# Gate logits behind the last gates, the pool half transposed ahead, a weight split ahead of the constants, the output in two stores

### Which function is being tuned?

```python
h = layer_norm(concat([meta, x]), ln_in_g, ln_in_b)
proj = einsum("btd,de->bte", h, w_in)                  # xr 1024 | gate_r 1024 | xp 512 | g_logits 2048
xc = causal_depthwise_conv4(xr) + conv_b
r, i = sigmoid(xc_blocks @ w_rg + b_rg), sigmoid(xc_blocks @ w_ig + b_ig)    # 4 blocks of 256
log_a = 8.0 * r * log_sigmoid(lru_L);  a = exp(log_a)
hs = scan(a, sqrt(-expm1(2 * log_a)) * i * xc)         # h_t = a_t h_(t-1) + b_t
y_a = (hs * gelu(gate_r)) @ w_proj_a
y_b = (pool_means(xp) @ pool_w * pool_scale) @ w_proj_b
gates = sigmoid(g_logits)
merged = gates[:D] * y_a + gates[D:] * y_b
h = layer_norm(ALPHA * h + merged @ w_out, ln1_g, ln1_b)
ids, wts = peer_retrieve(h, w_q, sub_keys)             # 8 heads x 16 of 16384 experts per token
ffn = sum_e(wts_e * gelu(expert_u[e] . h) * expert_v[e])
out = layer_norm(ALPHA * h + ffn, ln2_g, ln2_b)[:, 16:]
```

### What does the change do?

- `GLA_FILL` and `GLB_FILL` get a sixth fill: fill 4 keeps `glb` tiles 4 and 5, and the new fill 5, `glb` tiles 6 and 7, is multiplied after `gates_of(3)`, ahead of `yb`. In the stream `rnn` 11 comes ahead of these two tiles.
- The identity matmuls of `thb` (all four, on a semaphore `thb_ready`) come after the last `ya` product and ahead of those of `tha`; the four of `tha` follow in two pairs.
- On VectorE `weight_low(4)` runs ahead of `lru_constants` and no longer behind `conv(2)`; and `recurrence(2)` runs behind `xc_low(7)`, ahead of `recurrence(3)`, and no longer ahead of `conv(7)`.
- The store is two DMAs, one for each half of the columns, each of 64 partitions.

```diff
--- before.py
+++ after.py
@@ -73,8 +73,8 @@
 HEAD_COLS = 2 * P
 
 
-GLA_FILL = (2, 3, 5, C, C)
-GLB_FILL = (0, 0, 0, 4, C)
+GLA_FILL = (2, 3, 5, C, C, C)
+GLB_FILL = (0, 0, 0, 4, 6, C)
 
 RETRIEVE_AT = {6 + TOPK * rd: rd + 1 for rd in range(ROUNDS - 1)}
 
@@ -91,7 +91,7 @@
 STREAM = ([("gr", 0), ("gr", 1), ("rnn", 0), ("gr", 2), ("rnn", 1)] + [("gr", k) for k in range(3, C)]
           + logits(0) + logits(1) + [("rnn", m) for m in range(2, 5)] + [("xp", k) for k in range(C // 2)] + logits(2)
           + [("rnn", m) for m in range(5, 8)] + logits(3) + [("rnn", m) for m in range(8, 11)] + logits(4)
-          + [("rnn", 11)]
+          + [("rnn", 11)] + logits(5)
           + [("yb", k) for k in range(POOL_GROUPS)] + [("ya", k) for k in range(C)]
           + [(f"q{n}", k) for n in range(len(PIECES)) for k in range(len(PIECES[n]) * C // 2)])
 POS = {name: i for i, name in enumerate(STREAM)}
@@ -273,7 +273,8 @@
             sem(s) for s in ("ri_done", "ri_evac", "gi_done", "a2_done", "mm_done", "mult_done", "ya_ready"))
         pooled_ready, xp_ready, poolt_done, poolt_ready, mixt_done, mixt_ready = (
             sem(s) for s in ("pooled_ready", "xp_ready", "poolt_done", "poolt_ready", "mixt_done", "mixt_ready"))
-        mrg_ready, mgt_done, mgt_act, mgt_dve = (sem(s) for s in ("mrg_ready", "mgt_done", "mgt_act", "mgt_dve"))
+        thb_ready, mrg_ready, mgt_done, mgt_act, mgt_dve = (
+            sem(s) for s in ("thb_ready", "mrg_ready", "mgt_done", "mgt_act", "mgt_dve"))
         pst_ready, pst_done, nvar_ready, nsd_ready, h1_ready = (
             sem(s) for s in ("pst_ready", "pst_done", "nvar_ready", "nsd_ready", "h1_ready"))
         h1t_done, h1t_act, h1t_dve, q_done, q_ready, qt_done, qt_ready, s_ready = (
@@ -351,8 +352,10 @@
                 sp.dma_start(constant[:, :], source_d).then_inc(const_in, 16)
             stream(STREAM[POS[("xp", 0)]:])
             sp.wait_ge(out_ready, 2)
-            sp.dma_start(out_d.rearrange("t (h d) -> h t d", h=2), final[:, :]).then_inc(out_stored, 16)
-            sp.wait_ge(out_stored, 16)
+            for half in range(2):
+                sp.dma_start(out_d[:, half * HD:(half + 1) * HD], final[half * OWN:(half + 1) * OWN, :])\
+                    .then_inc(out_stored, 16)
+            sp.wait_ge(out_stored, 32)
 
         @block.gpsimd
         def _(pool):
@@ -439,19 +442,14 @@
                                                    tile_rows(t)[:, c * P:(c + 1) * P], ident[0:rows, 0:rows])
                     last.then_inc(tr_done, 1)
 
-            def square_transposes(banks, src, done, at=0, squares=HD // P, per_bank=2, ready=None, first=None):
+            def square_transposes(banks, src, done, at=0, squares=HD // P, per_bank=2, ready=None):
 
                 for b in range(0, squares, per_bank):
                     if ready is not None:
                         pe.wait_ge(ready, b // per_bank + 1)
                     for j in range(b, min(b + per_bank, squares)):
                         out = ps[:, banks[j // per_bank], j % per_bank * P:(j % per_bank + 1) * P]
-                        cols = slice(at + j * P, at + (j + 1) * P)
-                        if first is None:
-                            last = nc.tensor.transpose(out, src[:, cols], ident[:, :])
-                        else:
-                            mm(out, first[:, cols], ident[:, :], start=True, stop=False)
-                            last = mm(out, src[:, cols], ident[:, :], start=False, stop=True)
+                        last = nc.tensor.transpose(out, src[:, at + j * P:at + (j + 1) * P], ident[:, :])
                     last.then_inc(done, 1)
 
             def keep_warm(times, bank):
@@ -558,6 +556,7 @@
             gates_of(2)
             logits_of(4)
             gates_of(3)
+            logits_of(5)
             pe.wait_ge(mixt_ready, POOL_GROUPS)
             own_product("yb", range(POOL_GROUPS), YB_BANK, lambda g: mixt[:, g, :], POOL_GROUPS)
 
@@ -568,10 +567,20 @@
                 mm(ps[half * OWN:(half + 1) * OWN, O_BANK, (k % 4) * P:(k % 4 + 1) * P],
                    own_rows(k), alpha_ident[:, :], start=k % 4 == 0, stop=False)
 
+            def merged_out(j):
+                return ps[:, MGT_BANK[j // 2], j % 2 * P:(j % 2 + 1) * P]
+
             for c in range(C):
                 pe.wait_ge(ya_ready, c + 1)
                 own_product("ya", range(c, c + 1), YA_BANK, lambda k: yat[:, k, :], C)
-            square_transposes(MGT_BANK, tha, mgt_done, ready=mrg_ready, first=thb)
+            pe.wait_ge(thb_ready, 1)
+            for j in range(HD // P):
+                mm(merged_out(j), thb[:, j * P:(j + 1) * P], ident[:, :], start=j % 2 == 0, stop=False)
+            for b in range(2):
+                pe.wait_ge(mrg_ready, b + 1)
+                for j in (2 * b, 2 * b + 1):
+                    last = mm(merged_out(j), tha[:, j * P:(j + 1) * P], ident[:, :], start=False, stop=j % 2 == 1)
+                last.then_inc(mgt_done, 1)
 
             def chunk_of(t):
 
@@ -1047,10 +1056,12 @@
             conv(1)
             xc_low(0)
             xc_low(1)
+            weight_low(4)
             lru_constants()
             for n in range(2):
                 conv(2 * n + 2)
-                weight_low(3 * n + 4)
+                if n:
+                    weight_low(3 * n + 4)
                 conv(2 * n + 3)
                 weight_low(3 * n + 5)
                 for c in (2 * n, 2 * n + 1):
@@ -1064,11 +1075,11 @@
             recurrence(1)
             conv(6)
             weight_low(10)
-            recurrence(2)
             conv(7)
             weight_low(11)
             xc_low(6)
             xc_low(7)
+            recurrence(2)
             recurrence(3)
             for n in (2, 3):
                 for c in (2 * n, 2 * n + 1):
@@ -1081,7 +1092,7 @@
 
             dve.wait_ge(th_ready, 2)
             dve.wait_ge(*multiplied("yb"))
-            ch.done(V.scalar_tensor_tensor(thb[:, :], thb[:, :], 1.0, ps[:, YB_BANK, :], ALU.add, ALU.mult))
+            V.scalar_tensor_tensor(thb[:, :], thb[:, :], 1.0, ps[:, YB_BANK, :], ALU.add, ALU.mult).then_inc(thb_ready, 1)
             dve.wait_ge(*multiplied("ya"))
             for half in range(2):
                 cols = slice(half * QUARTERS, (half + 1) * QUARTERS)
```

### Where does the old version spend its time?

The page is one execution under the profiler, slowest core; times in us unless marked ns, Lnnn a source line. Parts: engine busy times, 40 slices in busy tenths (PEclk is TensorE's granted clock), DMA queues, the critical chain, the costliest instruction groups (busy, mean ns, idle before and its releaser), DMA issues.

```text
span 383.6 us, 4053 instructions; the slowest of 8 cores (375.3 to 383.6 us)
## 1 busy us (share of the span) xinstructions
PE 266.6 (70%) x1387; PEld 141.0 (37%) x1387; DVE 241.7 (63%) x602; ACT 115.4 (30%) x246; POOL 83.4 (22%) x84
## 2 busy tenths in 40 slices
PE   3889988999999979886608366265662456666850
PEld 3457878895997434643101000010010110001420
DVE  3898996466796751381898454994448954444461
ACT  1739434748869810104211000310001200000020
POOL 0000000000040100251405344144343164434000
PEclk9989998999999969998957755576556575555995
DMA  7999995883989999959999999999999999999920
GB/s 189 329 331 313 336 320 214 232 258 95 296 271 313 282 280 355 298 167 296 335 342 342 339 343 345 343 338 317 338 340 338 342 340 342 349 346 319 339 119 27
DMA packets 22423, 112.75 MB, mean 294 GB/s; under 512 B 2930, under 2 KB 3186, under 8 KB 14082
## 3 DMA queue, kind: packets, MB, share of 16 engines
q0 software_dynamic: 11008, 73.93, 57.6%
q1 hardware_dynamic: 11106, 38.45, 31.8%
q10 hardware_dynamic: 288, 0.11, 0.1%
HBM read 111.70 MB, written 0.26 MB: 292 GB/s over the span
## 4 chain that ended last, share of the span: by engine, by line
DMA 34%; PE 32%; DVE 21%; issue 6%; ACT 3%; POOL 1%; SPq 0%; DVEq 0%
DMA uv<-uv_d,idx 33%; PE ps L409 12%; PE ps L402 5%; PE ps L404 5%; PE ps L403 5%; DVE X L1004 2%; DMA htok<-xs_d 2%; PE ps L438 1%; DVE M L1034 1%; POOL uv L386 1%; DVE wlo L903 1%; PE ps L611 1%; PE ps L539 1%; DVE diag L1234 1%; DVE X L1032 1%
## 5 line engine op out<-in xcount | busy, mean ns | idle before, releaser
L409 PE MATMUL ps<-uv,diag 128*64 128x512 f32 x256 | 99.3, 882 | 83.3 <-DVE diag L1234 82.8
L1227 DVE CUSTOM_DVE_ANT_0 junk<-h1dup,uv 128x1024 f32<-128x1024 f32 x64 | 78.5, 1226 | 66.0 <-DMA uv<-uv_d,idx 65.7
L386 POOL DMA_INDIRECT uv<-uv_d,idx x63 | 73.0, 1159 | 119.3 <-PE ps L409 105.7
L409 PEld LDWEIGHTS ps<-uv,diag 128*64 128x64 f32 x256 | 17.4, 178 | 161.7 <-DVE diag L1234 158.2
L872 ACT ACTIVATE gz<-z 128x1 f32<-128x1 f32 x64 | 13.0, 203 | 148.0 <-DVE z L1227 148.0
L402 PE MATMUL ps<-ht_hi,whi 128*128 128x256 f32 (+1 forms) x128 | 37.8, 295 | 1.5 <-DVE ht_lo L911 1.5
L404 PE MATMUL ps<-ht_hi,wlo 128*128 128x256 f32 (+1 forms) x128 | 37.2, 291 | 0.0
L403 PE MATMUL ps<-ht_lo,whi 128*128 128x256 f32 (+1 forms) x128 | 37.0, 289 | 0.0
L363 POOL DMA_DIRECT2D wo<-wo_d x8 | 4.5, 574 | 108.1 <-PE ps L404 108.1
L402 PEld LDWEIGHTS ps<-ht_hi,whi 128*128 128x128 f32 x128 | 24.9, 194 | 4.8 <-issue 2.4
L403 PEld LDWEIGHTS ps<-ht_lo,whi 128*128 128x128 f32 x128 | 24.9, 195 | 0.0
(11 more groups left out here) (177 smaller groups left out, 370.5 us busy)
## 6 DMA issues: line engine op xcount, KB each, us to landing
ring<-wgl_d SPq DMA_DIRECT2D x16, 512.0 KB, 18.9
ring<-wq_d SPq DMA_DIRECT2D x16, 512.0 KB, 21.2
ring<-wrnn_d SPq DMA_DIRECT2D x12, 512.0 KB, 14.7
ring<-wgr_d SPq DMA_DIRECT2D x8, 512.0 KB, 15.0
ring<-wpa_d SPq DMA_DIRECT2D x8, 512.0 KB, 8.8
wo<-wo_d POOLq DMA_DIRECT2D x8, 512.0 KB, 11.2
ring<-wxp_d SPq DMA_DIRECT2D x4, 512.0 KB, 15.4
ring<-wpb_d SPq DMA_DIRECT2D x4, 512.0 KB, 5.5
```

What stands on the lines that cost most here:

```text
L386: G.indirect_dma_start(uv[:, j % BUFS, :], None, uv_d, bass.IndirectOffsetOnAxis(ap=idx[:, j:j + 1], axis=0))\
L409: last = mm(ps[half * OWN:(half + 1) * OWN, bank, :], stationary, tile[:, half * HD:(half + 1) * HD], start=start, stop=stop)
L1227: V.tensor_tensor_reduce(junk[:, :], h1dup[:, :], uv[:, j % BUFS, 0:D], 1.0, 0.0, ALU.mult, ALU.add, z[:, j:j + 1]).then_inc(z_ready, 1)
```

### How fast was the old version?

| | |
|---|---|
| median of 3 runs | 386.01 us |
| profiled execution | 385.45 us |
| its span, slowest core (3) | 383.6 us |
| spans of cores 0 to 7 | 383.4, 376.9, 378.7, 383.6, 383.0, 378.8, 375.3, 383.0 us |
| mean granted TensorE clock, cores 0 to 7 | 0.752, 0.783, 0.794, 0.787, 0.779, 0.789, 0.778, 0.755 |
| busy: TensorE, VectorE, ScalarE, GpSimd | 266.6, 241.7, 115.4, 83.4 us |
| DMA: moved, mean rate | 112.75 MB, 294 GB/s |

### What did the forecast say?

Core 3 sets the time, losing it at the first gates, the mixer's end and the store, with gathers of fixed length. 2.8 + 1.5 + 0.3 + 2.6 + 0.7 + 5.0 = 12.9 us off 386.0: 373.0 us, range 371 to 377, narrower 371.5 to 375.

### Did it help?

Faster: a run takes 3.2% less time than it did.

The changed kernel took 374.13 us, the median of 4 runs (373.42 to 374.53); beside it the kernel before took 386.15 us (4 runs, 385.15 to 393.26). The ratio is 0.968, 95% interval 0.9649 to 0.9711: faster. Some executions of any kernel on this chip fall into a slower state; medians and ranges here are of all executions, while ratios, and the gains in us worked out from them, use the undisturbed ones alone. The profiled execution took 373.42 us. All spans now lie within 3.2 us of each other, and core 6 sets the time; before, the four slowest cores lay up to 8.3 us above the fastest.

A forecast was written before the change was run, and what follows sets the result against it.

The forecast's parts named there:

- Front stall: Ahead of the first gates: TensorE no longer stands still waiting for `weight_low(4)`; gain 2.8 us.
- Clock of the first gates: First gates: without the standstill the clock stays up, so they take core 6's 6.04 us, not 7.57; gain 1.5 us.
- Earlier TensorE in the last gates: Last gates: with half the fill gone TensorE arrives sooner and ScalarE's one wait on it goes; gain 0.3 us.
- Clock at the end of the mixer: Last `ya` product to `wo`: with fewer waits the clock stays up, 4.22 us in place of 6.84; gain 2.6 us.
- Rival A: End of the mixer: the clock still falls on at least one core, costing 2.6 us, 375.6 us in all; chance 0.16.
- Pool half ahead: Behind the last `ya` product: transposing `thb` first removes TensorE's idle before the identity matmuls; gain 0.7 us.
- Store: Kernel's end: two DMAs with 64 rows outermost replace one that used 2 engines; gain 5.0 us.
- Rival C: Final store: the two halves go one behind the other at the old pace, 378.7 us; chance 0.05.
- Query weights and SP's queue: SP's load queue: reordered and later-issued loads, `q0` and `q1` tiles among them, lose no bandwidth; cost 0.
- Rival D: Query products: `q0` weights land too late and the kernel gets slower, 394 us if from 170 on; chance 0.01.
- The slowest core stays near 370.7: All cores: the others come out like core 3, so the slowest core's span stays near 370.7 us.
- rival B: Gathers: weight traffic bounds them, and 3.6 us of it falls inside them, 376.6 us if paid in full; chance 0.09.

The follow-up runs named there:

- fill alone: Kernel before with only half of fill 4 moved behind the last gates and `recurrence(2)` behind `xc_low(7)`; 384.2 us, ratio 0.993.
- the kernel with the fill back: Changed kernel with all four late `glb` tiles back between the third and the last gates; 378.66 us, ratio 0.9697.
- the two split stores: Changed kernel with each store's rows split by an outermost dimension of 2 or of 8; one run each, 375.13 and 373.88 us.
- the whole fill: Changed kernel with all four late `glb` tiles behind the last gates, none ahead of them; 376.23 us, ratio 0.9714.
- the store from ScalarE: Changed kernel with the second of its two stores issued from ScalarE's queue instead of SP's; 374.22 us, ratio 0.9671.
- the first four profiles: Kernel before with one part of the change each: store 382.36, `weight_low(4)` 381.75, fill with `recurrence(2)` 384.2, pool half 385.85 us.

### Why was the prediction right, and where it was off?

The prediction was 373.0 us, the result 374.13: inside its range and its own narrower one, 1.1 us low. Term by term:

- *Front stall, 2.8.* As foretold. `weight_low(4)` waited 0.52 us (0.6 reckoned); TensorE goes into the gates without a pause. `gated_input(0)` starts at 62.50, 63.3 was reckoned.
- *Clock of the first gates, 1.5.* 1.6 on core 3, and 5.93 us on all 8 cores. That the standstill was the cause is shown: filled with ten matmuls, the same gates ran at full clock, and a standstill of 2.69 us made elsewhere brought the clock down there, on all 8 cores. The prediction priced the fall by core 6, which had the same standstill and no fall; why it had none stays open.
- *Earlier TensorE in the last gates, 0.3.* Mis-sized: 72.04 to 71.91, 0.13 us. ScalarE bounds this stretch even more than I took it to: TensorE now waits 1.31 us for it inside the gates. `recurrence(2)`'s move, which I gave a part in it, is worth nothing that can be seen.
- *Clock at the end of the mixer, 2.6.* The size is right (fill alone: 4.22 us on every core) and so is the cover, the waits for `yat`. I had one wait left; there are two, 0.37 and 1.09 us. The cause as I put it is incomplete: without the first gates' standstill the clock fell on 1 or 2 of 8 cores with the waits unchanged. Either the fall in the first gates or the moment at which the waits come has a part in it, and no run here parts the two. What is shown is that the moved fill is enough, with the falls in the first gates or without them (none of 64 cores, 7 of which had fallen there). Rival A, 0.16, was not met.
- *Pool half ahead, 0.7.* 4.22 to 3.62: 0.6. I did not see that it would also shorten a fall (5.2 in place of 6.8 us); that would have made rival A cost 1.5 and not 2.6 us, as the two cores of the kernel with the fill back show.
- *Store, 5.0.* 5.1 to 5.2 by the tail, on every core. Rival C is out: 16 engines work where 2 did. The section of the Trainium skill from which the prediction takes its fit (DMA: Bandwidth & Descriptors, Anatomy of one DMA) gives it for DMAs of GpSimd's path, while SP issues these. Its estimate of 2.3 us for the second half came near all the same: the two landed 2.4 us after their issue (median, core 3).
- *Query weights and SP's queue, 0.* On core 3 they landed 21.6 us after their issue (median, 21.2 before). `q0` tile 3 was issued at 120.2 and landed at 139.4, 6 us sooner than reckoned, and TensorE took the query products from 148.3 on without a wait for them. Rival D is out.
- *The slowest core stays near 370.7.* This step failed, by 0.9 us. It rested on the gather stretch of core 3, 210.3 us. With the clock losses gone all cores reach their gathers within 2 us, so the longest gather stretch now picks the slowest core, and that was 211.4 us on core 6. Its excess is not weight traffic: from the landing of its third gather on it takes 197.4 us, where the mean of the cores is 195.9. The mean stretch went from 209.0 to 210.0, and rival B may have part of that. From the landing of the third gather on the means are 195.8 and 195.9 (6 and 8 cores), so the growth lies in the first three gathers; and between first gather and store the cores now move 67.6 MB on the mean and moved 67.3, 0.25 MB more, which at 320 GB/s is an estimated 0.8 us of the 3.6 that B would have charged. Between kernels it is no clearer: on one chip those whose gathers start at 161 us or later (store alone, pool half alone, fill alone) have means of 209.8, 210.2 and 210.2 us, those that start them some 4 to 8 us sooner (`weight_low(4)` alone, the two split stores, the whole fill, the store from ScalarE) 210.5 to 211.5, and the cores of one profile differ by 1 to 4 us. B's size stays open between nothing and some 1 us.

So the 12.9 us of the sum came as 12.0, and the 0.9 us between them lie in the gathers of the slowest core. That the total came so near is in part luck: which core is the slowest, and how long its gathers last, differs from one execution to the next, and the prediction had no term for it.

### What carries over to other kernels?

Price a standstill of TensorE twice, for its length and for the half-speed stretch behind it, and look at every core, since the slowest core pays for a fall that the others may not have; a few matmuls that have to run anyway, placed in the gap, save the second part. Before a part of the work is moved out of a place where it filled a wait, see how long that wait becomes: half of the fill moved gained, all of it moved lost 1.5 us against that. For a DMA at the very end, count the engines that carry it (closing packets, busy share) before its bytes.

### What was not expected of the hardware?

- The clock has a third level in these records. In the store-alone profile, core 2 runs its matmuls from 150 to 165 us at 0.81 while core 0, doing the same work, has 1.00:

```profile
150.00:155.00 5.00, 5.00 (x26) 0.81 1.01 313
155.00:160.00 5.00, 4.83 (x37) 0.81 0.99 356
```

In that profile the stretch from `wo` to the first gather is then 21.3 to 21.65 us and not 19.9. Ahead of the gathers the level came in all of the first four profiles, on four cores each: cores 2, 3, 6 and 7, then 0 to 3, then twice 0, 1, 6 and 7. The changed kernel's own profile has 1.00 up to 157 us; there the level comes later, on cores 2 and 3 from 157.6 and on 0 and 1 from 163.9 us. In the profiles of the whole fill and of the store from ScalarE two cores have it ahead of the gathers (4 and 5 from 154.7, 6 and 7 from 152.9 us). In every profile that has the level it comes to pairs of neighbours (0 and 1, 2 and 3, 4 and 5, 6 and 7) within 0.3 us of each other. The Trainium skill (TensorE: Matmul & The Clock Gate, Seeing it yourself) describes a limit of 13/16 of the clock, which takes a whole die once three of its cores run dense matmuls. The fraction agrees with 0.81; that a whole die is taken agrees with one of the first four profiles, in the other three it was two cores of each die, and in the two last named two cores of one.
- The gathers of these kernels took about 210 us on one chip and 214 on another, with the stages on TensorE equal to within some hundredths of a microsecond; the kernel before took 386.9 and 390.7 us. Where a few microseconds count, variants have to be compared on one chip or by stage.
